# VectorE instead of GpSimd for the low halves of one mixer's weights and of the norms' tiles

### What does this kernel compute?

```python
u = modulate(x, sh2, sc2)
proj = u @ w_in
xr, gr, conf_in, gate_a, gate_b = jnp.split(proj, IN_SPLITS, axis=-1)

xr = causal_depthwise_conv(xr, rnn_conv_w, rnn_conv_b)
hr = rg_lru(xr, rglru_w_r, rglru_b_r, rglru_w_i, rglru_b_i, rglru_lambda)
ya = (hr * jax.nn.gelu(gr)) @ rnn_w_proj

glu = conf_in[..., :D_CONV] * jax.nn.sigmoid(conf_in[..., D_CONV:])
hb = causal_depthwise_conv(glu, conf_dw_w, conf_dw_b)
hb = jax.nn.silu(layer_norm(hb, conf_ln_g, conf_ln_b))
yb = hb @ conf_w_proj

merged = jax.nn.sigmoid(gate_a) * ya + jax.nn.sigmoid(gate_b) * yb
out = merged @ mix_w_out
x = layer_norm(DEEPNORM_ALPHA * x + (1 + g2[:, None, :]) * out, ln2_g, ln2_b)
```

### Which lines change?

Every low half in the first mixer is made by VectorE, at new places in its program: before it waits for the product of the same name. The low halves of all eight tiles at every norm are made by VectorE as well. GpSimd keeps the weights' low halves at the start of the first feed-forward, in block two's mixer and where block three gives them to it. The diff is whole but for the norms and two small helpers of blocks two and three, which only lose the argument that named the engine.

```diff
--- before.py
+++ after.py
@@ -319,7 +319,7 @@
 
     def low_ready(self, k, *name):
 
-        return (self.GP if k % 2 else self.VE).at(*name, k)
+        return self.VE.at(*name, k)
 
 
 
@@ -496,7 +496,6 @@
     def pe_mixer1(self, e):
         t, r = self.t, self.r
         U, ready = (lambda k: (r(16 + k), r(8 + k))), (lambda k: self.low_ready(k, "mix1", "u"))
-        self.lane = "GP"
         drain(self.pe_first_products(e, "mix1", [((key, k), "w_in", f0 + k) for k in range(4)
                                                  for key, f0 in (("glu_gate", 24), ("glu", 16))], U, ready))
         for k in range(4, KD):
@@ -527,7 +526,6 @@
         drain(ya)
         drain(self.pe_linear(e, "yb", "conf_w_proj", range(8), lambda k: (r(24 + k), r(32 + k)),
                              lambda k: self.low_ready(k, "conf", "hb")))
-        self.lane = "VE"
         after = self.pe_residual_sums(e, "mix1", "mean", lambda k: t(48 + k), False)
         for f, _ in enumerate(self.pe_linear(e, "mix1_out", "mix_w_out", range(8), lambda k: (r(16 + k), r(8 + k)),
                                              lambda k: self.VE.at("mix1_low", k))):
@@ -1776,16 +1774,11 @@
         for k in range(KD):
             self.dve_modulated_tile(e, st, which, k, ready(k))
 
-    def split_low_tile(self, e, steps, st, first, high, k, name="u"):
-
-        if k % 2 == (steps is self.GP):
-            e.wait_ge(*self.AC.at(st, "u_high", k))
-            steps.after(e).tensor_tensor(self.r(first + k), self.t(first + k), self.r(high + k), ALU.subtract).then_inc(
-                steps.sem, steps.mark(st, name, k))
-
-    def split_low(self, e, steps, st, first, high, name="u"):
-        for k in range(KD):
-            self.split_low_tile(e, steps, st, first, high, k, name)
+    def split_low_tile(self, e, st, first, high, k, name="u"):
+
+        e.wait_ge(*self.AC.at(st, "u_high", k))
+        self.VE.after(e).tensor_tensor(self.r(first + k), self.t(first + k), self.r(high + k), ALU.subtract).then_inc(
+            self.VE.sem, self.VE.mark(st, name, k))
 
     def dve_low(self, e, low, high, x, ready, *name):
         VE = self.VE
@@ -1903,7 +1896,7 @@
         for k in range(KD):
             self.dve_modulation_first(e, k)
             self.dve_modulated_tile(e, "ffn1", 0, k, (self.loaded[f"x{k // 2}"], 16))
-            self.split_low_tile(e, VE, "ffn1", 8, 40, k)
+            self.split_low_tile(e, "ffn1", 8, 40, k)
         rate, neg_rate = self.small[:, 8:16], self.small[:, 16:24]
         lam = self.vec[:, VCOL["rglru_lambda"]:VCOL["rglru_lambda"] + 8]
 
@@ -1920,7 +1913,8 @@
                                self.dve_affine(e, 1, "ln1_g", "ln1_b", 104), self.dve_affine(e, 2, "ln2_g", "ln2_b", 136))
         pump(feed_forward(), rest, 1.33)
         drain(rest)
-        self.dve_layer_norm(e, "ffn1", pre, t, None, lambda k: self.split_low_tile(e, VE, "mix1", 8, 16, k))
+        self.dve_layer_norm(e, "ffn1", pre, t, "mix1", lambda k: self.split_low_tile(e, "mix1", 8, 16, k))
+        self.first_lows(e, VE, "mix1")
         self.dve_mixer1(e)
         self.first_lows(e, VE, "ffn2")
         drain(self.dve_feed_forward(e, "ffn2", KF, self.dve_residual(e, "ffn2", 2, pre,
@@ -1948,13 +1942,18 @@
                                          self.v("conf_dw_b", k), CONF_TAPS, "hb", k)
         conv = conf_conv()
         for k in range(KD):
+            if k >= 4:
+                self.lows(e, VE, "glu_gate", k)
             e.wait_ge(*AC.at("glu_gate", k))
+            if k >= 4:
+                self.lows(e, VE, "glu", k)
             e.wait_ge(*PE.at("glu", k))
             VE.after(e).tensor_tensor(GLU(k), S[k % 2], self.bank("glu", k), ALU.mult).then_inc(
                 VE.sem, VE.mark("glu", k, frees=("glu", k)))
             for _ in range(14 if k else 0):
                 next(conv)
         for k in range(KD):
+            self.lows(e, VE, "xr", k)
             for _ in range(4):
                 next(conv)
             e.wait_ge(*AC.at("xr", k))
@@ -1971,9 +1970,9 @@
                 yield
 
         def gates():
-            for f in range(3 * KD):
-                yield
-                yield
+            yield from self.dve_follow(e, "gr", range(8, 16), fine=True)
+            yield from self.dve_follow(e, "ga", range(32, 40), fine=True)
+            yield from self.dve_follow(e, "gb", range(40, 48), fine=True)
         pump(gates(), between(), 2.0)
         drain(scan)
         for k in range(KD):
@@ -1986,11 +1985,14 @@
             e.wait_ge(*PE.at(st, f))
             VE.after(e).tensor_tensor(dst(f), dst(f), self.bank(st, f), ALU.mult).then_inc(
                 VE.sem, VE.mark(st, f, frees=(st, f)))
+        self.lows(e, VE, "ya", 0)
         scale_by("ya", 0, GA)
-        self.dve_layer_norm(e, "conf", HB, low=lambda k: self.split_low_tile(e, VE, "conf", 32, 24, k, "hb"))
+        self.dve_layer_norm(e, "conf", HB, low=lambda k: self.split_low_tile(e, "conf", 32, 24, k, "hb"))
         for f in range(1, KD):
+            self.lows(e, VE, "ya", f)
             scale_by("ya", f, GA)
         for f in range(KD):
+            self.lows(e, VE, "yb", f)
             scale_by("yb", f, GB)
             VE.after(e).tensor_tensor(t(8 + f), GA(f), GB(f), ALU.add).then_inc(VE.sem, VE.mark("mix1_sum", f))
             self.dve_low(e, 8 + f, 16 + f, t(8 + f), AC.at("mix1_high", f), "mix1_low", f)
@@ -1998,7 +2000,7 @@
         for f in range(KD):
             self.lows(e, VE, "mix1_out", f)
             add(f, ("mix1_out", f))
-        self.dve_layer_norm(e, "mix1", GR, t, "ffn2", lambda k: self.split_low_tile(e, VE, "ffn2", 8, 40, k))
+        self.dve_layer_norm(e, "mix1", GR, t, "ffn2", lambda k: self.split_low_tile(e, "ffn2", 8, 40, k))
 
     def dve_recurrence(self, e):
         S, AC, VE = self.S, self.AC, self.VE
@@ -2591,8 +2593,6 @@
         self.pool_meet(e, "met0")
         e.wait_ge(self.loaded["constants"], 16)
         self.lows(e, self.GP, "blk2", "first", 0)
-        for k in range(KD):
-            self.split_low2(e, self.GP, k)
         self.first_lows(e, self.GP, "blk2")
         drain(self.pool_token_major(e, "gv"))
         drain(self.pool_follow(e, "gr2", range(12, 16)))
@@ -2673,30 +2673,17 @@
         e = GpSimdIssue(e)
         t, PE, AC, VE, GP = self.t, self.PE, self.AC, self.VE, self.GP
         for k in range(KD):
-            self.split_low_tile(e, GP, "ffn1", 8, 40, k)
             self.lows(e, GP, "ffn1", "first", k)
         self.pool_scaled(e, "ffn1", lambda k: t(16 + k), lambda k: [(self.loaded[f"x{k // 2}"], 16)])
-        self.lows(e, GP, "mix1", "first", 0)
-        self.split_low(e, GP, "mix1", 8, 16)
-        self.first_lows(e, GP, "mix1")
-        self.lows(e, GP, "ya", 0)
-        self.split_low(e, GP, "conf", 32, 24, "hb")
-        self.lows(e, GP, "ya", KD - 1)
         self.pool_scaled(e, "mix1", lambda k: t(48 + k), lambda k: [PE.at("ya", KD - 1), VE.at("ffn1", "scaled", k)],
                          self.affine(2), self.affine(3))
-        self.lows(e, GP, "yb", KD - 1)
-        self.split_low(e, GP, "ffn2", 8, 40)
         self.pool_scaled(e, "ffn2", lambda k: t(16 + k), lambda k: [VE.at("mix1", "scaled", k)], self.affine(6),
                          self.affine(7))
         self.pool_block2(e)
-        self.split_low(e, GP, "ffn3", 8, 40)
         self.pool_meet(e, "met4")
         self.lows(e, GP, "blk3", "first", 0)
-        for k in range(KD):
-            self.split_low3(e, GP, k)
         self.first_lows(e, GP, "blk3")
         self.lows(e, GP, "g3", 1, 0)
-        self.split_low(e, GP, "mlp", 8, 40)
```

More of the change, by code:

```diff
@@ L2029, in dve_block2 @@
         self.dve_meet(e, "met0")
-        self.dve_rms_norm(e, "rms2", t, U, "mix_norm_g_2", "um2", low=lambda k: self.split_low2(e, VE, k))
+        self.dve_rms_norm(e, "rms2", t, U, "mix_norm_g_2", "um2", low=lambda k: self.split_low2(e, k))
         drain(self.dve_gdn_rows(e))
@@ L2055, in dve_block2 @@
         self.dve_rms_norm(e, "out2", t, U, "ffn_norm_g_2", "ffn3", "in", first="ffn3",
-                          low=lambda k: self.split_low_tile(e, VE, "ffn3", 8, 40, k))
+                          low=lambda k: self.split_low_tile(e, "ffn3", 8, 40, k))
         self.first_lows(e, VE, "ffn3")
@@ L2343, in dve_block3 @@
         self.dve_meet(e, "met4")
-        self.dve_rms_norm(e, "rms3", t, lambda k: t(8 + k), "norm_mix_g_3", "um3", low=lambda k: self.split_low3(e, VE, k))
+        self.dve_rms_norm(e, "rms3", t, lambda k: t(8 + k), "norm_mix_g_3", "um3", low=lambda k: self.split_low3(e, k))
         drain(self.dve_ssd_rates(e))
@@ L2373, in dve_block3 @@
         self.dve_rms_norm(e, "out3", t, lambda k: t(8 + k), "norm_mlp_g_3", "mlp", "in", first="mlp",
-                          low=lambda k: self.split_low_tile(e, VE, "mlp", 8, 40, k))
+                          low=lambda k: self.split_low_tile(e, "mlp", 8, 40, k))
         self.first_lows(e, VE, "mlp")
@@ L2377, in dve_block3, with split_low2, split_low3 @@
```

(8 more changed lines are left out.)

### What does the profiler show before the change?

How to read it: one execution, slowest core, us unless ns; L and a number is a source line. 1 busy time by engine, 2 the same in 40 slices (tenths; PEclk the granted TensorE clock), 3 DMA queues, 4 the chain that set the end, 5 groups by cost and what they waited for, 6 DMA issues and landing times.

```text
span 4241.1 us, 40126 instructions
## 1 busy us (share of the span) xinstructions
PE 3680.0 (87%) x15604; PEld 2845.8 (67%) x15604; DVE 2070.5 (49%) x2625; ACT 1456.4 (34%) x1815; POOL 686.5 (16%) x328
## 2 busy tenths in 40 slices
PE   7998868889999787557998789997898888698998
PEld 6886656666888565434676578884686666586886
DVE  7556699734333446543333333333416666534433
ACT  2323216433222444434221222223435445323222
POOL 4000322241000343110221100002232221000000
PEclk9999989899999998767899899998999999898999
DMA  7553212122232111001011223221121111131322
GB/s 283 187 185 99 75 48 71 62 78 75 95 100 90 50 65 40 29 22 35 30 45 45 65 75 99 95 95 61 60 91 54 50 50 50 41 98 65 100 95 75
DMA packets 94110, 331.52 MB, mean 78 GB/s; under 512 B 10448, under 2 KB 11600, under 8 KB 93664
## 3 DMA queue, kind: packets, MB, share of 16 engines
q1 hardware_dynamic: 92336, 325.68, 23.3%
q10 hardware_dynamic: 1584, 3.28, 0.2%
HBM read 326.82 MB, written 2.10 MB: 78 GB/s over the span
## 4 chain that ended last, share of the span: by engine, by line
PE 68%; DVE 22%; ACT 7%; issue 2%; POOL 0%; DMA 0%; ACTq 0%; DVEq 0%; SPq 0%; POOLq 0%
PE bank L371 16%; PE bank L372 16%; PE bank L373 16%; DVE work L1894 7%; PE bank L416 3%; PE bank L440 2%; PE bank L441 2%; PE bank L442 2%; PE bank L375 2%; PE bank L782 2%; DVE scratch L1798 2%; DVE work L2464 1%; DVE work L1891 1%; DVE work L1825 1%; DVE work L1798 1%
## 5 line engine op out<-in xcount | busy, mean ns | idle before, releaser
L371 PE MATMUL bank<-work_split,weight_ring_high 128*128 128x512 f32 x3664 | 1506.9, 411 | 145.1 <-POOL weight_ring_low L1695 63.8
L372 PE MATMUL bank<-work_split,weight_ring_high 128*128 128x512 f32 x3664 | 1456.0, 397 | 0.0
L373 PE MATMUL bank<-work_split,weight_ring_low 128*128 128x512 f32 x3664 | 1453.5, 397 | 0.0
L371 PEld LDWEIGHTS bank<-work_split,weight_ring_high 128*128 128x128 f32 x3664 | 707.7, 193 | 358.4 <-issue 113.1
L1695 POOL TENSOR_TENSOR weight_ring_low<-weight_ring,weight_ring_high 128x1024 fp32r<-128x1024 f32 x220 | 540.1, 2455 | 2418.7 <-ACT weight_ring_high L1046 1671.4
L372 PEld LDWEIGHTS bank<-work_split,weight_ring_high 128*128 128x128 f32 x3664 | 708.1, 193 | 156.0 <-issue 15.4
L373 PEld LDWEIGHTS bank<-work_split,weight_ring_low 128*128 128x128 f32 x3664 | 705.5, 193 | 152.7
L1046 ACT ACTIVATE weight_ring_high<-weight_ring 128x1024 fp32r<-128x1024 f32 (+1 forms) x528 | 554.7, 1051 | 703.6 <-PE bank L373 487.2
L1695 DVE TENSOR_TENSOR weight_ring_low<-weight_ring,weight_ring_high 128x1024 fp32r<-128x1024 f32 (+1 forms) x308 | 371.8, 1207 | 413.2 <-ACT weight_ring_high L1046 407.9
L1894 DVE SCALAR_TENSOR_TENSOR work<-work,vector_columns 128x511 f32<-128x511 f32 (+7 forms) x264 | 248.7, 942 | 9.3
L440 PE MATMUL bank<-work_split,weight_ring_high 128*128 128x512 f32 x448 | 183.0, 409 | 63.0 <-DVE work_split L1783 37.1
(11 more groups left out here) (334 smaller groups left out, 3515.9 us busy)
## 6 DMA issues: line engine op xcount, KB each, us to landing
weight_ring<-weights SPq DMA_DIRECT2D x504, 512.0 KB, 3.3
work<-ada_w_T SPq DMA_DIRECT2D x72, 512.0 KB, 4.2
weight_ring<-weights SPq DMA_DIRECT2D x24, 384.0 KB, 3.0
weight_ring<-weights SPq DMA_DIRECT2D x24, 256.0 KB, 2.6
work<-x SPq DMA_DIRECT2D x4, 512.0 KB, 11.7
work<-rel_rows ACTq DMA_DIRECT2D x8, 256.0 KB, 2.7
out<-work SPq DMA_DIRECT2D x1, 2048.0 KB, 6.2
constant_columns<-constants SPq DMA_DIRECT2D x1, 1408.0 KB, 8.7
```

What stands on the lines that cost most here:

```text
L371: e.matmul(bank, pair(w[0], at), x, start=first, stop=False)
L372: e.matmul(bank, pair(w[0], at), x_low, start=False, stop=False)
L373: last = e.matmul(bank, pair(w[1], at), x, start=False, stop=end)
```

### How fast was the old version?

| | |
|---|---|
| time, median of 3 runs | 4246.57 us (4245.96 to 4246.78) |
| the profiled execution's own time | 4242.92 us |
| span of the profiled execution | 4241.1 us |
| TensorE (PE) busy | 3680.0 us, 87% |
| VectorE (DVE) busy | 2070.5 us, 49% |
| ScalarE (ACT) busy | 1456.4 us, 34% |
| GpSimd (POOL) busy | 686.5 us, 16% |
| weight low halves on GpSimd | 220, 2455 ns each |
| weight low halves on VectorE | 308, 1207 ns each |
| tile low halves at norms on GpSimd | 32, 1441 ns each |
| mean granted clock of TensorE | 0.923 |

### What was predicted before the run?

VectorE was taken to bound the first mixer from 500 to 550 us, TensorE from 750 to 800. 60 us of blocking less 40 of VectorE's halves, plus 2 at norms, minus 6 for waits: 16 us less, 4231 us, between 4217 and 4251.

### What happened to the run time?

Run time went down by 1.0%.

The kernel after took 4202.37 us (4201.30 to 4203.62, 4 runs) against 4246.26 us before (4 runs): ratio 0.9897, 95% interval 0.9880 to 0.9914.

What follows compares the result with a forecast made beforehand.

Steps and rivals of the forecast that it cites:

- The direction: Whole kernel: faster, 16 us less, with chances faster 0.68, within 0.2% 0.17, slower 0.15.
- the mechanism in the VectorE-bound part: First block's mixer: VectorE is held up about 2.0 us while GpSimd makes a weight half, seen in the convolution's taps.
- the term of 2 us for everything outside that part: Convolution's norm, where a 2.36 us half stands directly before TensorE, and the other norms: 2 us less in all.
- The net of blocking gone and VectorE's own halves: VectorE-bound part of the first mixer: 60 us of holding up go, 40 us of VectorE's halves come, 20 us less.
- VectorE bounds the mixer, and each GpSimd half costs it 2.0 us.: First mixer: VectorE busy 47.90 of 50 us from 500 to 550 us; taps take 0.76 or 2.73 us.
- The sum for the VectorE-bound part: 60 us of blocking go, 40 us of VectorE's own halves come.: First mixer: 30 GpSimd halves at 2.0 us go, about 32 VectorE halves at 1.24 us come, 20 us less.
- 6 us against it for waits.: VectorE runs in one order: TensorE's weights come only as far ahead, VectorE stands for late high halves; 6 us more.
- The strongest way to the other side: Gated products: VectorE waits up to 8 us at each of four tiles for half-clock TensorE, 32 us, ending near 4263.
- 2 us at the convolution's norm and the other norms.: A GpSimd half of 2.36 us directly before TensorE after the convolution's norm; there and at other norms 2 us less.
- the price of a half: On VectorE the subtraction making a weight half takes 1.24 us, against 2571 ns on GpSimd.

### Why was the prediction wrong?

The kernel became 44 us faster, where 16 were forecast. The direction and the mechanism in the VectorE-bound part were right. The step that failed is the term of 2 us for everything outside that part: between the two profiles it measured 8.9 us in the second half of the mixer, 6 to 8 of them from a prefetch that the prediction did not see, 2.0 us before the first norm, and 7.9 us behind the mixer, whose cause stays open. The net of blocking gone and VectorE's own halves was also sized about 5 us too small, and the waits 1 to 3 us too large.

The main cause of the measured gain is that GpSimd's subtractions blocked VectorE in the first mixer, where VectorE bounds the kernel: taking them away shortened the mixer up to the convolution's norm by 20.5 of the 39.3 us between the profiles. With GpSimd set to subtract again in the changed kernel, for nobody, it took 4289.17 us, 87 us more. With only the weights' halves moved, the prefetch included, the kernel took 4208.98 us, 32 us less than before; with only the norms' tiles moved 4243.85 us, no difference.

**VectorE bounds the mixer, and each GpSimd half costs it 2.0 us.** Held. From the first gated product to the end of the last scan, the same 303 instructions of VectorE were busy for 286.6 us before and 222.5 after, 64.1 us less for 34 subtractions gone from GpSimd, 1.89 us each. In the changed kernel with GpSimd at work for nobody it was 64.9 us for 34, 1.91 us each. The Trainium skill, page "SBUF — State Buffer", section "Who interferes with whom", says that a VectorE instruction with two SBUF inputs contends with a GpSimd instruction that reads SBUF and that the later one blocks fully. By that rule a tap, which reads two tiles, is blocked, and a product with one input in a PSUM bank is not. The trace of before agrees:

```profile
908.28 2.39 POOL L1695 TENSOR_TENSOR weight_ring_low<-weight_ring,weight_ring_high 128x1024 fp32r<-128x1024 f32 x1 [2.47 <-ACT weight_ring_high L1046]
...
908.86 0.69 DVE L1987 TENSOR_TENSOR work<-work,bank 128x512 f32<-128x512 f32 x1 [1.11 <-PE bank L373]
909.58 1.64 DVE L1995 TENSOR_TENSOR work<-work 128x512 f32<-128x512 f32 x1
```

The product with a bank runs through GpSimd's subtraction in 0.69 us; all 16 such products of that stage, with GpSimd at work beside them or not, took 686 to 689 ns. The sum of two tiles behind it takes 1.64 us and ends 0.55 us after GpSimd does; once GpSimd is silent the same sum takes 0.69 us.

**The sum for the VectorE-bound part: 60 us of blocking go, 40 us of VectorE's own halves come.** The count of 32 new halves held (39.2 us). The blocking was taken about 4 us too small, 64.1 us: the part ran past 750 us to the last scan at 765.9 us, with 34 of GpSimd's halves and not 30. The two together make 24.9 us where 20 were forecast.

**6 us against it for waits.** The sign held, the size was a little too large. VectorE's idle time in that part grew by 3.1 us, from 13.8 to 16.9, so the part became 21.8 us shorter, 300.4 to 278.6; and the way from the last scan to the convolution's norm grew by 1.7 us, from 75.8 to 77.5. TensorE did stand, once for 23.74 us, when its next weights came only after VectorE's taps, and its granted clock from 466 to 500 us was 0.69 where it had been 0.99. But VectorE bounds that part, and it idled only 2.1 us in all before its eight gated products. The strongest way to the other side, VectorE waiting up to 8 us at each of four tiles for a TensorE at half clock, did not come: the last products began 14.2 to 14.5 us apart, against 14 us of work forecast.

**2 us at the convolution's norm and the other norms.** This term failed. From the reciprocal of the convolution's norm to TensorE's first matmul behind it the way shortened from 20.5 to 19.0 us, as forecast. But nothing else was set for the kernel outside the VectorE-bound part, and that was far too little, in three places.

- The prefetch was not seen. The change also lets VectorE ask for its weights in the loop of the second projection, and so makes the first halves of the mixer's output projection before TensorE needs them; before, TensorE stood there 4.25 us and went on at a granted clock of 0.50. That line alone, added to the kernel before, made the stretch from the convolution's norm to the mixer's last norm 7.6 us shorter (the kernel 9 us, 4234.47); taken out of the changed kernel, it made the stretch 5.8 us longer (the kernel 13 us, 4215.01). The rest of both differences lies in stages that the line does not touch. It has nothing to do with which engine subtracts. In the diff it is one line among many alike, but the trace had it: the VectorE subtraction of 1.24 us at 938.89 us, from which the prediction took the price of a half, stands in the chain of waits because TensorE stood for it.
- The stage before the first norm shortened by 2.0 us. Three of the mixer's first weight halves were made there by GpSimd, and they held VectorE up as in the mixer. From the start of VectorE's last residual product to the reciprocal of the norm it took 13.9 us before and 11.95 after; it took 11.95 us in all profiles in which GpSimd makes nothing there, and 13.9 to 15.5 us in all in which it does (15.1 where it works for nobody).
- The stages behind the mixer shortened by 7.9 us between the two profiles. Moving the tiles of the norms alone moved nothing measurable (ratio 1.0003), so this isn't simply their price. In the profiles the feed-forwards of blocks two and three are each 1 to 2 us shorter in all kernels with the tiles moved, and the second one of block one is 1.5 to 2.7 us longer. The rest lies in the mixers of blocks two and three, and what brought it stays open.

In sum, by the profiles: 20.5 us up to the convolution's norm, 8.9 us from there to the mixer's end, 2.0 and 7.9 us elsewhere, 39.3 us. The other 4.6 us of the timed 44 are scatter: the profiled execution of before was 3.3 us faster than the median before, that of after 1.3 us slower than its own. What stays open is whether weights and tiles together really bring more than apart: 44 to 45 us (timed twice, 95% intervals 36 to 51 and 39 to 51 us) against 32 (26 to 39) and none. In the profiles the kernel with the weights alone is 8.0 us longer than the one with both; the largest parts of that are 5.1 us in block two's mixer and 5.1 us in block three's, where only the tiles of the norms at their heads differ. But the changed kernel without the prefetch, which has the tiles moved too, was just as slow in block two's mixer (1102.77 us), so the 5.1 us there do not go with the tiles.

### What carries over to other kernels?

Work given to GpSimd is not free for a VectorE that works on tiles in SBUF: compare what the instruction blocks (1.9 to 2.0 us here) with what it takes on VectorE itself (1.2 us), and keep it on GpSimd only where VectorE has time to spare. When a diff moves work to another engine, ask also of each new call when it now runs: a prefetch that came with it was worth 6 to 8 us of the 39 here. To tell an engine's blocking from its lateness, let it do the same work for nobody. Judge an edit by the time of the stage that it touches.

### What did the runs show of the hardware that was not expected?

Stages that an edit does not touch differ between profiles by several microseconds. Block two's mixer, from norm to norm, took 1099.58 us before, 1097.67 and 1097.73 us in two executions of the kernel after, and 1102.77, 1102.74, 1105.79, 1102.81 and 1103.49 us in the kernels after without the prefetch, after with the idle subtractions, before with the prefetch, with the weights alone and with the tiles alone. In that mixer the first two of these five have the program of the kernel after, the third and fourth that of before. TensorE's granted clock in a part of it goes with that: in 300 us of that mixer in before and in before with the prefetch (windows; the number ahead of the DMA share is the clock),

```profile
1700.00:2000.00 300.00, 183.89 (x708) 129.34 (x709) 144.80 (x249) 126.34 (x188) 41.00 (x19) 0.74 0.09 29
```

```profile
1688.30:1988.30 300.00, 185.92 (x696) 129.92 (x697) 143.32 (x244) 125.01 (x185) 40.87 (x19) 0.72 0.09 29
```

708 matmuls were done at 0.74 and 696 at 0.72. What sets it off was not tried, and whether it belongs to the kernel or to the execution is not shown: only the kernel after was profiled twice. Executions of one kernel differ by as much: 19 of the kernel before took from 4234.67 us (granted clock 0.924) to 4249.65 us (0.920), and those with the weights alone 4205.28, 4206.37, 4211.60 and 4211.82 us. So a difference of 5 us in such a kernel is no proof for the edit unless the stage that was edited shows it.

Not only instructions that read two tiles are held up. Before the first norm of the kernel before, VectorE makes small instructions on 128x8 columns, 0.17 us each. Under each of GpSimd's three subtractions there one of them took 2.20 to 2.38 us; the last stood right before the norm's sums:

```profile
401.27 2.38 POOL L1695 TENSOR_TENSOR weight_ring_low<-weight_ring,weight_ring_high 128x1024 fp32r<-128x1024 f32 x1 [2.52 <-ACT weight_ring_high L1046]
...
401.47 2.20 DVE L1938 TENSOR_SCALAR small<-vector_columns 128x8 f32<-128x8 f32 x1
403.70 0.17 DVE L1939 TENSOR_SCALAR small<-vector_columns 128x8 f32<-128x8 f32 x1
403.98 5.74 DVE L1806 TENSOR_TENSOR work<-work,bank 128x512 f32<-128x512 f32 x8
```

The product of one tile with a column that opens each tile of the 31-tap convolution took 0.55 us in the six places where GpSimd was silent at its start, and 2.45 and 2.50 us in the other two.

GpSimd's own subtraction is drawn out as well: 2.36 us where it ran alone behind the convolution's norm, 2.62 us in the second convolution before, where it met the taps, and up to 3.46 us in the changed kernel in which it worked for nobody, where it met two of VectorE's own subtractions (4.56 us for the two).
